# A streamed mixer layer on 8 cores: where the side and end loads stand in the queue, VectorE's order in a step, and the layout of the weight stream

**Profiler page.** One profiled execution on the slowest core, in us unless ns is written; L12 is line 12 of the kernel. 1 busy time (PEld: TensorE's weight loads), 2 busy tenths in 40 slices (PEclk: granted clock), 3 DMA queues, 4 the chain that ended last, 5 costly groups with the idle time before them and its releaser, 6 DMA issues.

```text
span 497.1 us, 5921 instructions; the slowest of 8 cores (488.4 to 497.1 us)
## 1 busy us (share of the span) xinstructions
PE 448.7 (90%) x2252; PEld 301.0 (61%) x2252; DVE 283.5 (57%) x459; ACT 158.0 (32%) x267; POOL 1.4 (0%) x5
## 2 busy tenths in 40 slices
PE   2866979999998999988889999999998999999994
PEld 0555858888676787545466646787644554556531
DVE  3898787898888963224122555776775443443302
ACT  4564235554343611121020232455541212022002
POOL 0000000000000000000000000000000000000000
PEclk9999989999998999999979999999999999999999
DMA  8999998989999968999999999988699999999793
GB/s 228 321 335 331 315 335 272 322 284 320 336 338 320 326 209 213 334 343 313 323 304 309 327 330 332 321 304 294 188 318 352 329 335 319 330 326 326 272 310 132
DMA packets 46023, 151.26 MB, mean 304 GB/s; under 512 B 5365, under 2 KB 6405, under 8 KB 45484
## 3 DMA queue, kind: packets, MB, share of 16 engines
q1 hardware_dynamic: 45628, 149.56, 92.2%
q10 hardware_dynamic: 336, 1.32, 1.0%
q0 software_dynamic: 32, 0.01, 0.0%
HBM read 150.33 MB, written 0.55 MB: 304 GB/s over the span
## 4 chain that ended last, share of the span: by engine, by line
PE 63%; DMA 19%; DVE 11%; ACT 3%; issue 2%; SPq 1%; DVEq 0%; ACTq 0%
DMA w_raw<-stream 17%; PE bank L640 9%; PE bank L777 8%; PE bank L641 8%; PE bank L642 8%; DVE w_raw L1278 5%; PE bank L798 4%; PE bank L746 3%; PE bank L859 2%; PE bank L861 2%; PE bank L860 2%; PE bank L685 2%; PE bank L688 2%; PE bank L691 2%; PE bank L788 2%
## 5 line engine op out<-in xcount | busy, mean ns | idle before, releaser
L1015 ACT ACTIVATE w_hi<-w_raw 128x512 fp32r<-128x512 f32 (+6 forms) x71 | 58.1, 826 | 120.1 <-DMA w_raw<-stream 101.9
L1218 DVE TENSOR_TENSOR w_lo<-w_raw,w_hi 128x512 fp32r<-128x512 f32 (+6 forms) x71 | 66.0, 939 | 29.4 <-ACT w_hi L1015 29.1
L777 PE MATMUL bank<-w_raw,xo_mix 128*64 128x512 f32 (+2 forms) x288 | 70.6, 553 | 1.2 <-ACT staged L1139 1.2
L640 PE MATMUL bank<-w_hi,h_hi 128*128 128x512 f32 (+1 forms) x128 | 46.6, 364 | 8.2 <-DVE w_lo L1218 8.2
L641 PE MATMUL bank<-w_lo,h_hi 128*128 128x512 f32 (+1 forms) x128 | 44.3, 346 | 0.0
L642 PE MATMUL bank<-w_hi,h_lo 128*128 128x512 f32 (+1 forms) x128 | 44.0, 344 | 0.0
L1291 DVE CUSTOM_DVE_ANT_0 w_raw<-w_raw,c_bc,half_g 128x1024 f32<-128x1024 f32 x16 | 21.5, 1341 | 33.8 <-DMA w_raw<-stream 33.4
L685 PE MATMUL bank<-h_hi,w_hi 128*128 128x512 f32 x112 | 30.1, 410 | 11.0 <-ACT h_hi L1072 11.0
L777 PEld LDWEIGHTS bank<-w_raw,xo_mix 128*64 128x64 f32 x288 | 21.7, 136 | 29.3 <-issue 25.9
L1278 DVE CUSTOM_DVE_ANT_0 w_raw<-w_raw,c_bc,b 128x2048 f32<-128x2048 f32 x16 | 38.5, 2408 | 1.1 <-DMA w_raw<-stream 1.1
L1278 DVE CUSTOM_DVE_ANT_0 w_raw<-w_raw,c_bc,cols 128x2048 f32<-128x2048 f32 x16 | 37.5, 2346 | 1.7 <-DMA w_raw<-stream 1.7
(11 more groups left out here) (214 smaller groups left out, 634.2 us busy)
## 6 DMA issues: line engine op xcount, KB each, us to landing
w_raw<-stream SPq DMA_DIRECT2D x233, 512.0 KB, 9.9
w_raw<-stream SPq DMA_DIRECT2D x18, 448.0 KB, 10.4
w_raw<-stream SPq DMA_DIRECT2D x18, 256.0 KB, 11.5
x_sb<-x SPq DMA_DIRECT2D x3, 1024.0 KB, 11.4
w_raw<-stream SPq DMA_DIRECT2D x7, 320.0 KB, 7.1
w_raw<-stream SPq DMA_DIRECT2D x8, 274.0 KB, 8.5
w_raw<-stream SPq DMA_DIRECT2D x8, 262.0 KB, 8.1
x_sb<-x ACTq DMA_DIRECT2D x1, 1024.0 KB, 8.0
```

What stands on the lines that cost most here:

```text
L640: pe.matmul(dst, a_hi, b_hi, start=first, stop=False)
L777: mm = pe.matmul(dst[rows, 0:n], xo_mix[:, k, 0:OWN], raw(w)[:, ws], start=k < 2, stop=k >= KT - 2)
L1015: act.activation(split(w)[0], raw(w), ACT.Copy).then_inc(hi_done, 1)
L1218: dve.tensor_tensor(lo, raw(w), hi.bitcast(F32), ALU.subtract).then_inc(lo_done, 1)
```

**Timings so far.**

| what | before |
|---|---|
| time, median of 3 runs | 502.22 us (501.89 to 503.82) |
| time of the profiled execution | 498.91 us |
| its span, slowest core (core 6) | 497.1 us |
| spans of the 8 cores | 488.4 to 497.1 us |
| mean granted TensorE clock, core 6 | 0.981 |
| TensorE matmul busy | 448.7 us (90%) |
| VectorE busy | 283.5 us (57%) |
| ScalarE busy | 158.0 us (32%) |
| share of the main DMA queue, of 16 engines' span | 92.2% |
| bytes moved, mean rate | 151.26 MB, 304 GB/s |
| stream loads of 512 KB, median time to landing | 233, 9.9 us |

**Computes.**

```python
# x (1, 512, 2048), c (1, 2048), DEPTH = 1, all float32
c_act = jax.nn.silu(c)
mod = c_act @ w_ada[l] + b_ada[l]                      # w_ada (2048, 6144)
shift, scale, gate = jnp.split(mod, 3, axis=-1)
h = _rms_norm(x, pre_norm[l]) * (1.0 + scale[:, None]) + shift[:, None]
proj = h @ w_in[l]
(u_a, gb_a, gc_a, z_a, q_f, k_f, v_f, f_f, z_f,
 q_n, kc_n, vc_n, ks_n, vs_n, kw_n, vw_n, g_n, z_n) = _split_columns(proj)
y_a = _short_conv(u_a, gb_a, gc_a, conv_w[l])
y_f = _forgetting_attention(q_f, k_f, v_f, f_f, b_forget[l])      # 6 heads of 128
y_n = _native_sparse_attention(q_n, kc_n, vc_n, ks_n, vs_n, kw_n, vw_n, g_n,
                               cmp_pe_k[l], cmp_w1_k[l], cmp_w2_k[l],
                               cmp_pe_v[l], cmp_w1_v[l], cmp_w2_v[l], rel_bias)
y = jnp.concatenate([y_a * silu(z_a), y_f * silu(z_f), y_n * silu(z_n)], axis=-1) @ w_out[l]
x = x + gate[:, None] * _rms_norm(y, post_norm[l])
```

**Patch.** Four things change. The nine side loads no longer stand in one block behind unit 107: one of them follows every fourth unit from unit 36 on, that is behind units 36, 40, ... 68. The end loads no longer share their place with `h_hi`, which the attention scores hold to the end of their jobs, but take the place of `c_bc`; `x_again` is loaded behind units 280 and 281, `g_bc` behind units 286 and 287. In a step of the first stage VectorE makes `h_lo` right behind the low half of the `first` weights, and the low halves of the early weights and the early sums follow; the sums of step k - 1 are made at the end of step k, where before the sums of step k - 2 stood behind the first pair of step k. Last, `stream` is a matrix of 128 rows of 278,912 floats (1.1 MB), row p with all that partition p gets, where before every unit was one contiguous block.

```diff
--- before.py
+++ after.py
@@ -238,7 +238,7 @@
 STEP_W = [[FIRST_AT[k]] + [EARLY_AT[e] for e in range(NE) if EARLY[e][0] == k] for k in range(KT)]
 TAIL_W = [EARLY_AT[e] for e in range(NE) if EARLY[e][0] == KT]
 
-LATE_AFTER = WEIGHTS[N_FIRST] + 6
+LATE_AFTER, LATE_STEP = 6 * (ADA_PER + 2), 4
 
 
 def last_of(kind, of):
@@ -376,8 +376,9 @@
 
 
 TASKS = plan_tasks()
-SCORE_LAST = max(w for w in TASKS for name, i in TASKS[w] if name == "score")
-END_AFTER = WEIGHTS[max(GATE_AT, SCORE_LAST) + 1] + NRAW + 1
+GATE_ROW = next(w for w in TASKS for name, i in TASKS[w] if name == "gate_row")
+X_AFTER = [GATE_LAST + NRAW, GATE_LAST + NRAW + 1]
+GATE_AFTER = [WEIGHTS[GATE_ROW + 3] + NRAW + n for n in range(2)]
 
 TURNS = ("vf_turn", "own_turn", "hid_turn", "cmp_kv", "cum", "gate_row", "turn")
 TURN = {task: n for n, task in enumerate(t for w in sorted(TASKS) for t in TASKS[w] if t[0] in TURNS)}
@@ -430,9 +431,8 @@
         c_diag = at("c_diag", [P, KT, P], F32, base)
         x_squares = at("x_squares", [P, 3, D], F32, base + 4 * D)
 
-        (g_bc, x_again, fin, y_sq_out, y_sq, y_rstd), _ = row(
-            [("g_bc", [P, 2, S], F32), ("x_again", [P, 2, S], F32), ("fin", [P, 2, S], F32), ("y_sq_out", [P, S], F32),
-             ("y_sq", [P, 2], F32), ("y_rstd", [P, 1], F32)], base)
+        (fin, y_sq_out, y_sq, y_rstd), _ = row(
+            [("fin", [P, 2, S], F32), ("y_sq_out", [P, S], F32), ("y_sq", [P, 2], F32), ("y_rstd", [P, 1], F32)], base)
 
         (w_raw, w_hi, c_bc), o = row(
             [("w_raw", [P, NRAW, SLOT], F32), ("w_hi", [P, NSPLIT, SLOT], F32R), ("c_bc", [P, D], F32)], o)
@@ -441,6 +441,7 @@
         qk_hi = at("qk_hi", [P, KT, P], F32R, end_of["w_hi"] - 4 * NSPLIT * SLOT)
         qk_lo = at("qk_lo", [P, KT, P], F32R, end_of["w_hi"] - 4 * NSPLIT * SLOT + 4 * KT * P)
 
+        (g_bc, x_again), _ = row([("g_bc", [P, 2, S], F32), ("x_again", [P, 2, S], F32)], end_of["c_bc"] - 4 * D)
         g_rows = at("g_rows", [KT, P], F32, end_of["c_bc"] - 4 * D)
         (xo_mix, own3), o_late = row([("xo_mix", [P, KT, HALO], F32), ("own3", [P, KT, HALO, 2], F32R)], o)
         (cum_T, head_rows, causal), o2 = row(
@@ -594,8 +595,7 @@
                         sp.wait_ge(ada_used, A_OF[u - NRAW] + 1)
                     else:
                         sp.wait_ge(unit_used, W_OF[u - NRAW] + 1)
-                src = stream[P * UNIT_AT[u]:P * (UNIT_AT[u] + n)].rearrange("(p n) -> p n", p=P)
-                sp.dma_start(w_raw[:, u % NRAW, 0:n], src).then_inc(raw_in[u % NRAW], 16)
+                sp.dma_start(w_raw[:, u % NRAW, 0:n], stream[:, UNIT_AT[u]:UNIT_AT[u] + n]).then_inc(raw_in[u % NRAW], 16)
 
             for u in range(NL):
                 load(u)
@@ -604,29 +604,31 @@
                     sp.wait_ge(xT_mm, 4 * ST)
                     sp.dma_start(xo_T[:, :, :].rearrange("p k n -> p (k n)"), own_cols).then_inc(x_in[ST], 16)
                     sp.dma_start(cst[:, 2 * P:], consts[:, P:]).then_inc(shapes_in, 16)
-                if u == LATE_AFTER:
-
+                late, rest = divmod(u - LATE_AFTER, LATE_STEP)
+                if rest == 0 and late == 0:
+                    sp.wait_ge(t5_out, 16)
+                if rest == 0 and 0 <= late < HN:
+                    src = bass.AP(tensor=t5_dram.tensor, offset=late * DIST, ap=[[1, OWN], [1, S]])
+                    sp.dma_start(bias_t[late % 2 * OWN:(late % 2 + 1) * OWN, late // 2, :], src).then_inc(bias_in, 16)
+                elif rest == 0 and late in (HN, HN + 1):
+                    w, src = ((0, w2_k), (1, w2_v))[late - HN]
+                    sp.dma_start(w2[:, w, :, :], src[0].rearrange("(k p) n -> p k n", p=P)).then_inc(late_in, 16)
+                elif rest == 0 and late == HN + 2:
                     sp.dma_start(bf[:, :], b_forget.broadcast_to([P, HF])).then_inc(late_in, 16)
-                    for w, src in ((0, w2_k), (1, w2_v)):
-                        sp.dma_start(w2[:, w, :, :], src[0].rearrange("(k p) n -> p k n", p=P)).then_inc(late_in, 16)
-                    sp.wait_ge(t5_out, 16)
-                    for h in range(HN):
-                        src = bass.AP(tensor=t5_dram.tensor, offset=h * DIST, ap=[[1, OWN], [1, S]])
-                        sp.dma_start(bias_t[h % 2 * OWN:(h % 2 + 1) * OWN, h // 2, :], src).then_inc(bias_in, 16)
                 if u == CAUSAL_AFTER:
 
                     sp.wait_ge(unit_used, OWN3_END + 1)
                     sp.dma_start(causal[:, :], causal_in).then_inc(causal_loaded, 16)
-                if u == END_AFTER:
-
-                    sp.wait_ge(s_mm, NJ)
-                    for n in range(2):
-                        src = x_own[0:OWN, :].rearrange("q (h n c) -> q h n c", h=2, n=2)[:, :, n, :]
-                        sp.dma_start(x_again[n * OWN:(n + 1) * OWN, :, :], src).then_inc(end_in, 16)
+                if u in X_AFTER:
+                    n = X_AFTER.index(u)
+                    sp.wait_ge(ada_used, len(ADA))
+                    src = x_own[0:OWN, :].rearrange("q (h n c) -> q h n c", h=2, n=2)[:, :, n, :]
+                    sp.dma_start(x_again[n * OWN:(n + 1) * OWN, :, :], src).then_inc(end_in, 16)
+                if u in GATE_AFTER:
+                    n = GATE_AFTER.index(u)
                     sp.wait_ge(gate_out, 16)
-                    for n in range(2):
-                        src = bass.AP(tensor=gate_dram.tensor, offset=n * S, ap=[[0, OWN], [2 * S, 2], [1, S]])
-                        sp.dma_start(g_bc[n * OWN:(n + 1) * OWN, :, :], src).then_inc(end_in, 16)
+                    src = bass.AP(tensor=gate_dram.tensor, offset=n * S, ap=[[0, OWN], [2 * S, 2], [1, S]])
+                    sp.dma_start(g_bc[n * OWN:(n + 1) * OWN, :, :], src).then_inc(end_in, 16)
 
 
             for h in range(2):
@@ -1320,22 +1322,23 @@
                 ins.then_inc(pe_set, 1)
 
             for k in range(KT):
-                if k == 2:
-                    set_positions()
                 for q in range(ADA_PER // 2):
                     ada_pair(ADA_PER * k + 2 * q)
-                    if k == OWN_NORM and q == 0:
-                        dve.wait_ge(x_std, ST + 1)
-                        fence(dve.reciprocal(own_rstd[:, :, :], own_rstd[:, :, :]))
-                        dve.tensor_tensor(xo_T[:, :, :], xo_T[:, :, :], own_rstd[:, :, :].to_broadcast([P, KT, HALO]),
-                                          ALU.mult).then_inc(own_normed, 1)
-                    if q == 0 and k >= 2:
-                        early_sums(k - 2)
-                for w in STEP_W[k]:
-                    lo_half(w)
+                lo_half(STEP_W[k][0])
                 dve.wait_ge(h_full, k + 1)
                 dve.tensor_tensor(h_lo[:, k, :], x_mix[:, k % 2, :], h_hi[:, k, :].bitcast(F32),
                                   ALU.subtract).then_inc(h_ready, 1)
+                for w in STEP_W[k][1:]:
+                    lo_half(w)
+                if k == 1:
+                    set_positions()
+                if k == OWN_NORM - 1:
+                    dve.wait_ge(x_std, ST + 1)
+                    fence(dve.reciprocal(own_rstd[:, :, :], own_rstd[:, :, :]))
+                    dve.tensor_tensor(xo_T[:, :, :], xo_T[:, :, :], own_rstd[:, :, :].to_broadcast([P, KT, HALO]),
+                                      ALU.mult).then_inc(own_normed, 1)
+                if k >= 1:
+                    early_sums(k - 1)
             n_ada = [ADA_PER * KT]
 
             def ada_before(u):
@@ -1343,7 +1346,6 @@
                     ada_unit(n_ada[0])
                     n_ada[0] += 1
 
-            early_sums(KT - 2)
             for w in TAIL_W[:2]:
                 ada_before(WEIGHTS[w])
                 lo_half(w)
@@ -1624,7 +1626,7 @@
     for kind, where, n in LOADS:
         if kind == "ada":
             n, half = where
-            blocks.append(ada[half * HALF:(half + 1) * HALF, n * P:(n + 1) * P].T.reshape(-1))
+            blocks.append(ada[half * HALF:(half + 1) * HALF, n * P:(n + 1) * P].T)
             continue
         elif kind == "early":
             _, t, k0, k1 = EARLY[where[0]]
@@ -1636,7 +1638,7 @@
         elif kind == "fk":
             p, half, hh = where
             c0 = K_F + (2 * p + hh) * P
-            blocks.append(inw[8 * half:8 * half + 8, :, c0:c0 + P].transpose(2, 0, 1).reshape(-1))
+            blocks.append(inw[8 * half:8 * half + 8, :, c0:c0 + P].transpose(2, 0, 1).reshape(P, -1))
             continue
         elif kind == "cmp":
             q = where[0] % 8
@@ -1648,8 +1650,8 @@
             k, step = where[1], where[2]
             parts = [OWN_PANELS[where[0]][:2]] if kind == "own" else [p[:2] for p in PANELS[where[0]]]
             block = np.concatenate([inw[k:k + step, :, c0:c0 + w] for c0, w in parts], axis=2)
-        blocks.append(np.ascontiguousarray(block.transpose(1, 0, 2)).reshape(-1))
-    return np.concatenate(blocks)
+        blocks.append(np.ascontiguousarray(block.transpose(1, 0, 2)).reshape(P, -1))
+    return np.concatenate(blocks, axis=1)
 
 
```

**Predicted.** The prediction took the one DMA queue, at 92% of the span, to set the time. Its terms gave 502.2 - 4 - 1 - 1 = 496.2, stated as 497 us, 488 to 503.5 us in 8 of 10 cases.

**After the run.** Change in run time: +0.79%.

The changed kernel took 506.24 us (median of 14 runs, 504.03 to 520.58) beside 502.56 us of the kernel before on the same chip (14 runs). The ratio is 1.0079, 95% interval 1.0059 to 1.0099: slower by 0.8%. The profiled execution took 504.60 us; the slowest core (core 7) spans 502.7 us. Runs with one die (cores 0 to 3, or 4 to 7) at a lower clock, such as the longest, are left out of the ratios, and where a profiled execution had such a die, the cores of the other one are read.

A forecast was written before the change was run, and what follows sets the result against it.

The forecast's parts named there:

- 4 us from the side loads: Nine side loads spread behind every fourth stream load, at an estimated 60 to 110 us: 4 us gained.
- 1 us from the end loads: End loads at 460 to 480 us move by 1 to 8 units, no longer wait for the last scores: 1 us gained.
- 1 us from VectorE's order: In the steps, the residual of h before the second subtraction and the sums frees a slot earlier: 1 us gained.
- The block of side loads loses 5.2 us of transfers.: Between 182.1 and 190.5 us the queue's engine issues only nine side transfers (1.0 MB); 1.7 MB, 5.2 us, is lost.
- There the 3.1 us of side loads fall into 3.6 us of DMA idle.: At 60 to 110 us the 1.0 MB still costs 3.1 us, but DMA engines idled 6% of 60 us, 3.6 us.
- The matrix keeps the size of each piece, so I count nothing.: In the weight stream, each piece per partition stays 4 KB, so the matrix counts for nothing.
- the strongest way to the other side: Stream reads of 128 rows 1.1 MB apart lower the rate 3%, costing 13 us: 509 us; slower in all 0.14.

The follow-up runs named there:

- the change, second profile: The changed kernel as it is, run once more beside its variants on another chip: 500.85 us beside 498.68 us of the kernel before, ratio 1.0056 (1.0022 to 1.0091).

**Why the prediction was wrong.**

The forecast was 497 us, faster by 1%, as 4 us from the side loads, 1 us from the end loads, 1 us from VectorE's order and nothing from the matrix. The kernel became 0.8% slower.

**The main cause: the nine side loads, moved singly into the first stage, together with the matrix, the `stream` in 128 rows of 1.1 MB.** Beside the new end loads and VectorE's new order, either one alone costs 0.2% or nothing, and both together cost 1.2 to 1.4%. The four combinations took, as ratios to the kernel before:

| | side loads in one block, behind unit 107 | side loads singly, behind units 36 to 68 |
|---|---|---|
| stream in contiguous blocks | 0.9937 (0.9906 to 0.9968) | 0.9957 (0.9941 to 0.9973) |
| stream as a matrix | 0.9954 (0.9937 to 0.9971) | 1.0079 (1.0059 to 1.0099); in another job 1.0056 (1.0022 to 1.0091) |

If the parts added up, the last cell would be 0.9957 x 0.9954 / 0.9937 = 0.9974. It is 1.05% above that, and 0.8% with the other job's 1.0056. By the intervals of the four ratios, which come from four jobs on different chips, an estimate of the uncertainty is 0.4% and 0.5%. On the kernel before, the matrix alone cost more, 0.5% (1.0050, 1.0025 to 1.0075); reckoned with that, 0.7% and 0.5% are left over. Undoing the side loads alone, or the matrix alone, turned the loss into a gain of 0.4 to 0.5%.

How the stages shift is seen at three points, each the start of one matmul on TensorE (the last of the `first` units in the last step of the first stage, the first of the keys' units, the last of the output projection), median of the 8 cores, in us:

| kernel | last step | first keys' unit | last output matmul |
|---|---|---|---|
| before | 167.6 | 361.2 | 485.6 |
| matrix alone | 168.8 | 362.8 | 488.8 |
| change without moved side loads and without matrix (cores 0 to 3) | 165.2 | 359.1 | 481.4 |
| change without the moved side loads | 165.7 | 360.9 | 485.0 |
| change without the matrix | 171.8 | 362.2 | 485.8 |
| the change | 175.2 | 369.1 | 493.9 |
| the change, second profile (cores 4 to 7) | 172.5 | 364.9 | 489.3 |

The profiles come from several jobs and chips, so a difference of 1 or 2 us between rows may be the chip's. The moved side loads delay the last step by 6.6 us with blocks (171.8 - 165.2) and by 9.5 and 6.8 us with the matrix (175.2 and 172.5, less 165.7). Behind it, up to the keys' units, the queue has no side loads left to bring and wins time back. With blocks that stretch took 190.4 us instead of 193.9 us, 3.5 us regained; with the matrix it took 193.9 and 192.4 us instead of 195.2 us, 1.3 and 2.8 us regained. In 250 to 330 us the queue moved 325 GB/s without the matrix, but 315 and 316.5 GB/s in the two profiles of the change. That points to a matrix that costs most where the kernel has to catch up, but it isn't shown: the differences are hardly larger than those between chips, and the matrix with the side loads in one block moved only 318.5 GB/s there and was faster than the kernel before. That the two parts hurt each other is shown by the ratios; in which stage they do is not.

**"The block of side loads loses 5.2 us of transfers."** This was the misread step: a size read from one core, and only one side of the account. From 180 to 190 us the DMA share was 0.54 on core 6 while the block was issued, and the prediction took the block for the cause. The median of the eight cores was 0.90, and behind 205 us TensorE idled for a median of 4.6 us, not 8.0. Right ahead of the block the queue had already waited for a free slot in 13.5 of 14.1 us. In the changed kernel, with no side load there, the queue waited for a slot in 22.5 of 24 us from 176 us on, and the median share of 160 to 205 us fell from 0.91 to 0.87: the side loads had filled part of a pause that full slots make. The block was not free, as TensorE's idle time in 205 to 250 us did fall to 1.8 us, 2.8 us less, when it was gone, and was 5.4 us with the block put back into the changed kernel. But the same loads delayed the end of the first stage by more than 6 us in their new place, and with the block put back the kernel was no slower.

**"There the 3.1 us of side loads fall into 3.6 us of DMA idle."** That idle time, 6% of 60 to 120 us, was counted as room for the side loads, while VectorE's new order was counted as a gain beside it. Both draw on the same slack. With VectorE's order changed and the side loads left in their block, the queue is busy without a pause in 60 to 120 us and moves 322 GB/s instead of 307. What is then put into that stretch delays the end of the stage, by 6.6 us with blocks, twice the 3.1 us of the bytes alone; why it is twice is not shown. The matrix on its own, where the stage still had slack, delayed the last step by 1.2 us.

**"The matrix keeps the size of each piece, so I count nothing."** The prediction named as the strongest way to the other side that rows 1.1 MB apart would lower the rate by 3%. Such a loss was real: the rate fell in the change by the 3% it assumed (medians of 200 to 330 us: 324 to 314 GB/s). The 13 us that it set against this were too much: the matrix alone moved 322.5 GB/s there and cost 0.5%, and beside the moved side loads it cost 1.2%. Counting nothing was a miss of 2.5 us for the matrix alone, and of some 6 us beside the moved side loads. The Trainium skill's page "DMA: Bandwidth & Descriptors", section "Latency and other measured facts", tells of copies between HBM tensors, in tiles of 128 rows of 16 KiB, that run slower when the row pitch is a large power of two (512 KiB and up), and at full rate again when 4 KiB are added to a pitch of 4 MiB. This row of 1,115,648 bytes is no power of two, and yet it cost 0.5%; with rows of 295 x 4096 bytes and every unit in a slot of its own the matrix alone cost nothing (1.0005).

**End loads and VectorE's order, 1 us each.** Together, without the other two parts, they gained 0.6% (0.9937), 3 us, where 2 us were forecast: right in kind and in size. The DMA share of 460 to 480 us rose from 0.86 to 1.02. They were not run one by one.

**What stays open.** Which property of the matrix costs is not settled. Beside the moved side loads even the padded matrix took 1.0035 (1.0010 to 1.0060), and moved by 512 bytes 1.0023 (0.9991 to 1.0055), where the contiguous blocks took 0.9957 (0.9941 to 0.9973): there, rows that lie far apart seem to cost by themselves, though the jobs and chips differ. A start 512 bytes off a multiple of 4096 cost nothing (0.9998 with blocks; 1.0023 against 1.0035 in the padded matrix inside the change). For the matrix alone, which cost nothing when padded, there are left the length of the row and the 5,504 of 29,824 pieces that start off multiples of 256 bytes in the packed row. The same page, section "How a descriptor splits into AXI transactions", says that a read which does not start at a multiple of 256 bytes begins at the boundary below and carries unused bytes. That fits the matrix alone against its padded form, though no run separated it from the row's length. It can't explain a loss in the first stage, where all pieces of the packed row still start at multiples of 512 bytes.

The packets do not explain why the two parts slow each other. With the new end loads and VectorE's order, a packet of 4 KB took 196.3 ns with neither part, 197.9 ns with the single side loads, 200.8 ns with the matrix and 203.1 ns with both (medians of the eight cores, of cores 4 to 7 in the second profile of the change, which gives 203.1 ns as well). These nearly add up, to 202.4 ns, while the kernel's times do not. That mechanism stays open.

**What to carry to other kernels.**

A gap in the DMA share with transfers standing in it is not yet a gap made by them: look at what the queue's engine waited for just ahead of it, and look at all cores. If it waited for a full ring of slots, side loads placed there fill a pause in part, and moving them pays only if the new place costs less than the old one. Slack is spent once: when two parts of a change draw on the same idle time, price the second one as if the first had already taken it. A change of layout that keeps every piece's size still needs its own measurement in a kernel whose DMA queue is busy for 92% of the span, and best together with the changes it comes with.

**What the runs showed of the hardware.**

A load of 128 pieces of 4 KB, 1,115,648 bytes apart, ran slower than the same pieces in one contiguous block, by 0.5% of the kernel's time, and the same pieces in rows of 1,208,320 bytes with starts at multiples of 4096 did not (1.0005). Beside single side loads in the first stage that padded form took 1.0035, against 0.9957 of the contiguous blocks. In the trace the mean time of one 4 KB packet, over all 29,824 of a core, was 196.6 ns in the kernel before (core 6), 200.1 ns with the matrix and the side loads in one block (core 6), and 202.9 ns in the change (core 6).

With all eight cores loading at once, the cores moved 326.5 GB/s in 20 to 60 us of the kernel before and 328.5 GB/s in its 365 to 450 us (medians of the cores, DMA share 1.00 and 0.99). The Trainium skill's page "HBM Reference", section "Specifications (TRN2)", gives about 358 GB/s as a core's share when both cores of a pair load; the traces stay below it.
